# LayerNorm root by Newton steps on VectorE, and the first attention scores ahead of the last block's normalisation, in an eight-core transformer layer

**Profile.** One profiled execution on the slowest core, in us unless ns is written; L12 is line 12 of the kernel. 1 busy time (PEld: TensorE's weight loads), 2 busy tenths in 40 slices (PEclk: granted clock), 3 DMA queues, 4 the chain that ended last, 5 costly groups with the idle time before them and its releaser, 6 DMA issues.

```text
span 1037.6 us, 19876 instructions; the slowest of 8 cores (1025.3 to 1037.6 us)
## 1 busy us (share of the span) xinstructions
PE 872.6 (84%) x6746; PEld 496.6 (48%) x6820; DVE 686.6 (66%) x1042; ACT 552.9 (53%) x876; POOL 357.0 (34%) x399
## 2 busy tenths in 40 slices
PE   0279999887646688687997999999999999999993
PEld 0234444344325577674554555555555555555541
DVE  4345465463436589563797887876866866876786
ACT  1022443435357688684756555555555555555663
POOL 3012023020211111200002665664655655654673
PEclk9999999999977899989998999999999999999996
DMA  9996144240562955912430507006007007000223
GB/s 170 170 203 155 51 111 95 57 111 2 123 126 35 133 68 77 131 26 82 142 102 21 92 2 122 1 11 112 1 1 122 1 1 122 2 1 1 82 82 162
DMA packets 57027, 80.74 MB, mean 78 GB/s; under 512 B 4449, under 2 KB 41569, under 8 KB 56930
## 3 DMA queue, kind: packets, MB, share of 16 engines
q0 software_dynamic: 40512, 41.75, 26.5%
q1 hardware_dynamic: 16418, 37.73, 12.0%
HBM read 99.38 MB, written 8.39 MB: 104 GB/s over the span
## 4 chain that ended last, share of the span: by engine, by line
PE 62%; DVE 11%; DMA 9%; ACT 8%; issue 7%; POOL 1%; another core or an unknown queue 0%; DVEq 0%; ACTq 0%; POOLq 0%; SPq 0%
PE psbig L668 13%; PE psbig L675 13%; PE psbig L689 13%; PE psbig L481 11%; DMA sb_wm<-w_mod 4%; DMA sb_wmS<-w_mod 3%; PE psbig L636 3%; ACT sb_pT L757 3%; PE psbig L564 3%; PE psbig L596 2%; DVE sb_xm L1014 1%; DVE sb_pT L941 1%; DMA sb_bst<-btab 1%; DVE sb_gl L1002 1%; ACT sb_gl L792 1%
## 5 line engine op out<-in xcount | busy, mean ns | idle before, releaser
L1090 POOL TENSOR_TENSOR sb_vl<-sb_vl,sb_v 128x410 f32<-128x410 f32 (+1 forms) x110 | 120.8, 1098 | 283.6 <-DVE sb_vl L1008 283.6
L668 PE MATMUL psbig<-sb_h2T,sb_wupg 128*128 128x412 bf16 (+1 forms) x880 | 172.3, 339 | 1.1 <-DVE sb_gl L1005 1.1
L689 PE MATMUL psbig<-sb_wdn,sb_hid 128*128 128x512 bf16 x663 | 161.2, 384 | 12.3 <-POOL sb_hid L1097 9.1
L675 PE MATMUL psbig<-sb_h2T,sb_wupv 128*128 128x412 bf16 (+1 forms) x880 | 171.1, 337 | 0.0
L481 PE MATMUL psbig<-sb_hT,sb_win 128*128 128x512 bf16 (+3 forms) x655 | 135.0, 360 | 25.2 <-ACT sb_sg L724 4.8
L1097 POOL TENSOR_TENSOR sb_hid<-sb_sl,sb_vl 128x410 bf16<-128x410 f32 (+1 forms) x110 | 133.0, 1209 | 23.1 <-POOL sb_vl L1090 22.8
L757 ACT ACTIVATE sb_pT<-psbig 128x896 bf16<-128x896 f32 (+1 forms) x136 | 117.3, 903 | 36.2 <-PE psbig L596 33.6
L792 ACT ACTIVATE sb_gl<-psbig,sb_fcb,sb_fcw 128x410 f32<-128x410 f32 (+1 forms) x110 | 75.8, 689 | 102.8 <-PE psbig L668 102.8
L668 PEld LDWEIGHTS psbig<-sb_h2T,sb_wupg 128*128 128x128 bf16 x880 | 86.2, 98 | 75.6 <-issue 3.3
L1014 DVE TENSOR_TENSOR sb_xm<-psbig,sb_xm 128x1024 f32<-128x1024 f32 x96 | 116.0, 1216 | 6.8 <-PE psbig L689 6.8
L675 PEld LDWEIGHTS psbig<-sb_h2T,sb_wupv 128*128 128x128 bf16 x880 | 86.0, 98 | 67.3 <-issue 0.2
(11 more groups left out here) (128 smaller groups left out, 1191.3 us busy)
## 6 DMA issues: line engine op xcount, KB each, us to landing
sb_xt<-x SPq DMA_DIRECT2D x19, 512.0 KB, 4.9
sb_wm<-w_mod POOLq DMA_DIRECT2D x16, 512.0 KB, 7.8
sb_xr<-x SPq DMA_DIRECT2D x16, 512.0 KB, 3.7
out<-sb_xm SPq DMA_DIRECT2D x16, 512.0 KB, 2.6
sb_wupg<-w_up POOLq DMA_DIRECT2D x4, 1024.0 KB, 11.4
sb_wupv<-w_up POOLq DMA_DIRECT2D x4, 1024.0 KB, 15.5
sb_wdn<-w_down POOLq DMA_DIRECT2D x4, 1024.0 KB, 19.6
sb_bst<-btab SPq DMA_DIRECT2D x8, 448.0 KB, 8.1
```

Source lines behind the costliest of these rows:

```text
L668: mm = T.matmul(PS[bg][:, 0:no + 2], wupg[s][:, kc, i * 128:(i + 1) * 128], h2T[:, kc, o0:o0 + no + 2], start=(kc == 0), stop=(kc == 7))
L675: mm = T.matmul(PS[bg + 1][:, 0:no + 2], wupv[s][:, kc, i * 128:(i + 1) * 128], h2T[:, kc, o0:o0 + no + 2], start=(kc == 0), stop=(kc == 7))
L689: mm = T.matmul(PS[b0 + half][:, :], hid[:, i, t * 128:(t + 1) * 128], wdn[s][:, i, half * 512:(half + 1) * 512], start=(i == 0), stop=(i ...
L1090: G.tensor_tensor(vl[k][:, 0:no], vl[k][:, 0:no], v2[k][:, 0:no], ALU.add).then_inc(g_va, 1)
```

**Timings so far.**

- median of 3 runs: 1038.77 us (1037.37 to 1084.7)
- profiled execution: 1038.63 us; span of its slowest core 1037.6 us
- spans of the cores: 1025.3 to 1037.6 us
- TensorE matmul busy: 872.6 us (84%)
- VectorE busy: 686.6 us (66%)
- ScalarE busy: 552.9 us (53%)
- GpSimd busy: 357.0 us (34%)
- chain that ended last: TensorE 62%, VectorE 11%, DMA 9%, ScalarE 8%, issue 7%

**Reference program.**

```python
# x (4, 4096, 1024), ctx (4, 256, 1024); one layer
h = modulate(rms_norm(x, g_norm1), sh1, sc1)
q, k, v, a, g = split(h @ w_in, [512, 1024, 1536, 2048])       # w_in (1024, 2560)
y_na = neighbourhood_attention(q, k, v, k_c, v_c)              # 8 heads, 8x16 window + 256 context keys, one softmax
u = a * sigmoid(g)                                             # conformer_conv
u = depthwise_conv(u, conv_w, conv_b)                          # width 31
xc = u - mean(u, -1); var = mean(xc * xc, -1)                  # layer_norm over 512 channels
y_cv = silu(xc * rsqrt(var + 1e-6) * ln_g + ln_b)
x = x + gt1 * (concat(y_na, y_cv) @ w_out)
h2 = modulate(rms_norm(x, g_norm2), sh2, sc2)
gate, val = split(depthwise_conv(h2 @ w_up, ffn_w, ffn_b))     # width 3, 2 x 2816 channels
x = x + gt2 * ((silu(gate) * val) @ w_down)
out = rms_norm(x, g_final)
```

**Patch.**

- The reciprocal root of the variance no longer uses ScalarE's square root and VectorE's reciprocal. VectorE adds epsilon, makes a first guess from the bits of the number read as an integer (-0.5 times the bits plus a constant), and does three Newton steps of three operations each: 11 operations on a 128x410 float tile per block in place of one reciprocal. `convr` becomes three steps of the schedule.
- Convolution steps, `convt` too, are now laid behind the context projections without a halt, so the list of the last block is two steps longer.
- `qprep` 0 and 1 and `qk` 0 and 1 stand ahead of what is left of the last block. Scores from the third on wait on TensorE for the block's last VectorE operation.
- The last block's four chunks have a buffer each, and their swishes (`convy`) come on ScalarE behind score 5.

```diff
-            if g < len(GROUPS) or not (conv and conv[0] and conv[0][0] == "convt"):
-                out += [x for x in conv[:1] if x]
-                conv = conv[1:]
+            out += [x for x in conv[:1] if x]
+            conv = conv[1:]
...
-                    conv += [("conv", b, c) for c in range(4)] + [("convs", b), ("convr", b)] + [("convt", b, c) for c in range(4)]
+                    conv += [("conv", b, c) for c in range(4)] + [("convs", b)] + [("convr", b, i) for i in range(3)] + [("convt", b, c) for c in range(4)]
...
-    out += [x for x in conv if x]
+    out += [("qprep", 0), ("qprep", 1), ("qk", 0), ("qk", 1)] + [x for x in conv if x]
     out += [("modload", 0), ("modload", 1)]
...
-    out += [("qprep", 0), ("qprep", 1), ("qk", 0), ("qk", 1)]
...
+        if n == 3:
+            out += [("convy", NCB - 1, c) for c in range(4)]
...
+        tmL = [sb(r, f"tmL{i}", [128, CN], F32) for i in range(4)]
...
                     if n == 0:
-                        q.wait_ge(v_ln, LN * NCB)
...
+                    if n >= 2:
+                        q.wait_ge(v_ln, LN * NCB)
...
-                elif kind == "convs":
-                    b = step[1]
-                    n = CBLOCKS[b][1]
-                    q.wait_ge(v_init, 2)
-                    q.wait_ge(v_ln, LN * b + 3)
-                    A.activation(rsd[:, 0:n], rsd[:, 0:n], AF.Sqrt, bias=epsT[:, 0:1]).then_inc(a_rsd, 1)
-                elif kind == "convt":
+                elif (kind == "convt" and step[1] < NCB - 1) or kind == "convy":
...
+                    V.tensor_scalar(rsd[:, 0:n], rsd[:, 0:n], EPS, None, ALU.add).then_inc(v_ln, 1)
...
+                    V.tensor_scalar(tm[1].bitcast(I32)[:, 0:n], rsd.bitcast(I32)[:, 0:n], -0.5, 1597463007.0,
+                                    ALU.mult, ALU.add).then_inc(v_ln, 1)
                 elif kind == "convr":
-                    V.reciprocal(rsd[:, 0:n], rsd[:, 0:n]).then_inc(v_ln, 1)
+                    b, i = step[1:]
+                    n, s0 = CBLOCKS[b][1], LN * b + 5 + 3 * i
+                    root = rsd if i == 2 else tm[1]
+                    V.tensor_tensor(tm[0][:, 0:n], tm[1][:, 0:n], tm[1][:, 0:n], ALU.mult).then_inc(v_ln, 1)
+                    V.scalar_tensor_tensor(tm[0][:, 0:n], tm[0][:, 0:n], -0.5, rsd[:, 0:n], ALU.mult, ALU.mult).then_inc(v_ln, 1)
+                    V.scalar_tensor_tensor(root[:, 0:n], tm[0][:, 0:n], 1.5, tm[1][:, 0:n], ALU.add, ALU.mult).then_inc(v_ln, 1)
```

More of the change, by code:

```diff
@@ L8 @@
 BF16 = mybir.dt.bfloat16
+I32 = mybir.dt.int32
 AF = mybir.ActivationFunctionType
@@ L324, in build @@
         r = Region(U4_LO, HI)
+        tmL = [sb(r, f"tmL{i}", [128, CN], F32) for i in range(4)]
+        r = Region(U4_LO, HI)
         wmS = sb(r, "wmS", [128, 8, 2 * D], BF16)
@@ L397, in build @@
             sem("a_" + n) for n in ("c", "cr", "ssq", "q", "sg", "v", "etab")]
-        a_cvb, a_sqb, a_rsd, a_yc, a_ex, a_ssq2, a_std2, a_xn2, a_hh = [
-            sem("a_" + n) for n in ("cvb", "sqb", "rsd", "yc", "ex", "ssq2", "std2", "xn2", "hh")]
+        a_cvb, a_sqb, a_yc, a_ex, a_ssq2, a_std2, a_xn2, a_hh = [
+            sem("a_" + n) for n in ("cvb", "sqb", "yc", "ex", "ssq2", "std2", "xn2", "hh")]
         a_gl, a_vl, a_v2, a_sl, a_ssq3 = [sem("a_" + n) for n in ("gl", "vl", "v2", "sl", "ssq3")]
@@ L439, in build, with tm_of @@
         CBANK = (4, 5, 6, 7)
-        LN = 12
+        def tm_of(b, c):
+            return tmL[c] if b == NCB - 1 else tm[c % 2]
+        LN = 22
         def tm_done(b, c):
-            return LN * b + 4 + 2 * c + 2
+            return LN * b + 14 + 2 * c + 2
         def h_buf(g):
@@ L749, in act @@
                     q.wait_ge(v_ln, tm_done(b, c))
-                    A.activation(yT[:, 4 + c, tok0:tok0 + n], tm[c % 2][:, 0:n], AF.Silu,
+                    A.activation(yT[:, 4 + c, tok0:tok0 + n], tm_of(b, c)[:, 0:n], AF.Silu,
                                  bias=lnbT[:, c:c + 1], scale=lngT[:, c:c + 1]).then_inc(a_yc, 1)
@@ L912, in dve @@
                                            ALU.mult, ALU.subtract).then_inc(v_ln, 1)
-                elif kind == "convr":
-                    b = step[1]
-                    n = CBLOCKS[b][1]
-                    q.wait_ge(a_rsd, b + 1)
-                    V.reciprocal(rsd[:, 0:n], rsd[:, 0:n]).then_inc(v_ln, 1)
+                    q.wait_ge(v_ln, s0 + 3)
+                    V.tensor_scalar(rsd[:, 0:n], rsd[:, 0:n], EPS, None, ALU.add).then_inc(v_ln, 1)
+                    q.wait_ge(v_ln, s0 + 4)
+                    q.wait_ge(a_yc, 4 * b)
+                    V.tensor_scalar(tm[1].bitcast(I32)[:, 0:n], rsd.bitcast(I32)[:, 0:n], -0.5, 1597463007.0,
+                                    ALU.mult, ALU.add).then_inc(v_ln, 1)
+                elif kind == "convr":
+                    b, i = step[1:]
+                    n, s0 = CBLOCKS[b][1], LN * b + 5 + 3 * i
+                    root = rsd if i == 2 else tm[1]
+                    q.wait_ge(v_ln, s0)
+                    V.tensor_tensor(tm[0][:, 0:n], tm[1][:, 0:n], tm[1][:, 0:n], ALU.mult).then_inc(v_ln, 1)
+                    q.wait_ge(v_ln, s0 + 1)
+                    V.scalar_tensor_tensor(tm[0][:, 0:n], tm[0][:, 0:n], -0.5, rsd[:, 0:n], ALU.mult, ALU.mult).then_inc(v_ln, 1)
+                    q.wait_ge(v_ln, s0 + 2)
+                    V.scalar_tensor_tensor(root[:, 0:n], tm[0][:, 0:n], 1.5, tm[1][:, 0:n], ALU.add, ALU.mult).then_inc(v_ln, 1)
                 elif kind == "convt":
@@ L920, in dve @@
                     n = CBLOCKS[b][1]
-                    q.wait_ge(v_ln, LN * b + 4)
+                    q.wait_ge(v_ln, LN * b + 14)
                     q.wait_ge(a_sqb, 4 * b + c + 1)
-                    q.wait_ge(a_yc, 4 * b + c - 1)
-                    V.scalar_tensor_tensor(tm[c % 2][:, 0:n], PS[CBANK[c]][:, 0:n], cbT[:, c:c + 1], mean[:, 0:n],
+                    if b < NCB - 1:
+                        q.wait_ge(a_yc, 4 * b + c - 1)
+                    else:
+                        q.wait_ge(p_cv, 4 * NCB)
+                    V.scalar_tensor_tensor(tm_of(b, c)[:, 0:n], PS[CBANK[c]][:, 0:n], cbT[:, c:c + 1], mean[:, 0:n],
                                            ALU.add, ALU.subtract).then_inc(v_ln, 1)
                     q.wait_ge(v_ln, tm_done(b, c) - 1)
-                    V.tensor_tensor(tm[c % 2][:, 0:n], tm[c % 2][:, 0:n], rsd[:, 0:n], ALU.mult).then_inc(v_ln, 1)
+                    V.tensor_tensor(tm_of(b, c)[:, 0:n], tm_of(b, c)[:, 0:n], rsd[:, 0:n], ALU.mult).then_inc(v_ln, 1)
                 elif kind == "qprep":
```

**Estimate beforehand.** The prediction took the front stage's end as decisive, where TensorE idles 21.25 us ahead of the first scores. Terms -3.2 - 4 + 1 + 5.5 gave about -1 us, with a little less stall 1037 us, range 1027 to 1048.

**Effect.** Change in run time: -0.6%.

| | before | after |
|---|---|---|
| median | 1038.07 us (4 runs) | 1031.62 us (4 runs, 1031.02 to 1032.19) |
| ratio of the runs | | 0.994, 95% interval 0.9923 to 0.9957 |
| span of the profiled slowest core | 1037.6 us (core 2) | 1030.0 us (core 3) |

The account below looks back on a forecast made before the run.

Parts of the forecast that it names:

- the sum: Whole kernel: -3.2 - 4 + 1 + 5.5 = about -1 us, and a little less TensorE stall, for 1037 us.
- The tables start earlier by 4 us: End of the front: the last block's longer list starts the bias tables earlier against the convolution, put at 4 us.
- a little less stall: Elsewhere in the front: TensorE would stall a little less; no size given.
- Root and two table loads, 3.2 us, leave the tables' chain: Between the second and third bias table: removing square root and two table loads on ScalarE saves 3.2 us.
- The Newton operations and ScalarE's relief cancel: Other four blocks: 8.4 us of added VectorE operations each against 3.2 us off ScalarE, counted as zero.
- The slower way that was named: All five blocks: Newton operations delay key copies and transposed tiles by 3 us each, 15 us in all, to 1054 us.
- 8.2 us sooner, then mostly given back: Front's end: first two scores follow the last table 8.2 us sooner; VectorE's chunk work and ScalarE's swishes mostly undo it.
- The four swishes with two table loads: ScalarE's queue, where it is busy without a break: four swishes at 728 ns and two table loads add 5.5 us.
- The third exponential 11 us after the last table, against 10: Start of the scores: third exponential about 11 us after the last bias table, against some 10 before.
- the very number of the sum: VectorE before the third score: third Newton step and eight chunk operations, 11 operations at 0.76 us, 8.4 us.

**Why the prediction was right, and which of its terms were wrong.**

**The main cause.** The gain comes from two more steps per block in the list of work, a side effect of splitting the root in three. Two empty steps behind each block's reciprocal, with no change of arithmetic or of the order of scores, took the kernel to 0.9793 of its time (1019.41 us against 1040.15). The whole change reaches only 0.994, because its other two parts cost time: the Newton arithmetic some 8 us (with the Newton steps in those places and the old order the kernel took 0.9873 of its time, against 0.9793 with the steps empty, 0.8% of 1040 us) and the new order of scores and swishes another 3 to 7 us (0.994 against 0.9873 is 7, the mean times in the traces give 3.4).

**The range held.** 1037 us was predicted, 1027 to 1048, and 1031.62 us measured; within 2% was right. But the sum, about -1 us, was made of terms that were off by more than its result, and they offset each other: the longer list gave some 21 us where 4 were counted, the Newton arithmetic cost 8 where nothing was. That the total came out near is in good part luck.

**"The tables start earlier by 4 us": the term that was mis-sized.** The longer list was counted only at its end, as an earlier start of the bias tables, besides "a little less stall" of TensorE without a number. In the kernel after the tables start 11.2 us sooner. With two empty steps and nothing else the first score's exponential came 19.9 us sooner (296.0 against 315.9). One part is the front itself, where the projections end 9.1 us sooner, 8.0 us of it idle time of TensorE that is gone: before, the fourth block's root on ScalarE fell among the gates, and TensorE waited 2.99 us at once for a tanh behind a square root and two table loads, and it waited for key copies, casts and loads besides. The other part is the tables' place. With the empty steps but the tables kept in their old place the kernel took 0.9884 of its time (12 us), with only the tables' exponentials two steps earlier 0.9924 (8 us). The tables' chain also grew shorter by more than its operations. When the tables start early, each load lands sooner (over all cores 4.9 us on average with the empty steps, against 6.4 before). They then keep clear of the loads of the modulation columns (512 KB each), which start with the last projection: before, the 26 table loads still in flight with one of those took 8.2 us, the other 38 took 5.2. That is read from the traces; no run took those loads away.

**"Root and two table loads, 3.2 us, leave the tables' chain."** With the arithmetic alone changed, that chain shrank from 19.7 to 17.9 us, so by 1.8 us (with the longer list from 14.5 to 13.4, by 1.1); the rest may be time in which ScalarE would have waited for a table's load anyway.

**"The Newton operations and ScalarE's relief cancel": wrong.** The prediction set the Newton operations on VectorE against ScalarE's relief from roots and table loads and counted the two as zero. ScalarE lost 16.6 us of work and VectorE gained 16.5 us, but they are not worth the same in the front. The arithmetic in a single step, without the longer list, made the kernel slower, 1.0066 (about 7 us), and the projections ended 10.8 us later in its trace. VectorE does the gate products, key copies and transposed tiles in program order, and TensorE's three projection banks wait for it. The slower way that was named, Newton operations that delay all five blocks by 3 us each and 15 us in all, was the right mechanism at about twice its size: 7 to 8 us. It was hidden because the list steps gave back some 21 us.

**"8.2 us sooner, then mostly given back": right.** The first two scores were to follow the last table at once, and the chunks and swishes to take most of that back. With square root and reciprocal put back in the kernel after, the first exponential came 8.3 us sooner and the seventh 0.3 us; there three of the last block's four chunks stand ahead of the scores, so only part of the chunks' price is in it. The four swishes with two table loads were put at 5.5 us; between the sixth and seventh exponential the kernel after spends 6.1 us against 0.8 before, so 5.3 us, as foreseen.

**"The third exponential 11 us after the last table, against 10": too small.** It came 15.1 us after (305.3 against 290.2). The tables now end so early that they no longer set the time; the last projection (the projections end at 289.3 us) and VectorE's queue do, where six Newton operations of the last block stand ahead of the first score, 290.22 to 294.65 us in core 3. So the first exponential comes 4.8 us after the last table, not at once. Between scores 1 and 3 the third Newton step and the chunks put 8.4 us (10.3 against 1.9 us), the very number of the sum, but in part by luck: the eleven operations themselves took 7.3 us (298.87 to 306.15), 0.66 us each and not 0.76, and the masking of the first scores ahead of them and the matmuls behind them made up the rest. Scores ahead of the normalisation bring nothing here once the tables are no longer what the scores wait for (the Newton arithmetic in three steps with the old order took 1027.48 us): in this kernel the third score waits for the whole normalisation anyway, and the swishes, which ran beside VectorE's chunks before, stand in ScalarE's queue alone.

**What to carry to other kernels.**

Where one list sets the order of work for all engines, an edit that makes one part's list longer moves everything behind it, and that can outweigh the edit's own arithmetic: test the spacing with empty steps first, then each part alone. Moving work to the engine whose queue the accumulation banks wait for need not be an even trade, even if the busy times are: here 16 us from ScalarE to VectorE made the kernel about 7 us slower. Placing the first operations of a stage ahead helped here only as far as the next ones didn't wait for the work that was pushed back.

**What the runs showed of the hardware.**

- A reciprocal of a 128x410 float tile took VectorE 2714 ns, the Newton steps' operations with two tensor operands 582 to 587 ns, and the two with one tensor in SBUF and constants 375 ns, the one on the bits as integers too. Neither is a rule: the mean (one tensor, which lies in PSUM, and a constant) took 583 ns, and the chunks' first operation (a tensor in PSUM, the mean and a column of constants) 640. Eleven operations in place of one added 3.3 us of busy time a block (16.5 us over five).
- A bias table's load (448 KB) took 5.2 us on average when no load of a modulation column was in flight with it, 8.2 us when one was (kernel before, 38 and 26 loads over the eight cores).
- A switch of ScalarE's functions cost 1283 ns in all 16 places of the kernel before and nothing visible beside it, also where ScalarE had no idle time before the load: exponential, table load and next function stand end to end in the kernel after (the sixth score's exponential starts at 310.06 us and takes 0.81, the load starts at 310.89, the swish at 312.19). The Trainium skill, page "ScalarE: Activation LUTs", section "What ACT_TABLE_LOAD costs", gives about 1283 ns for the load, which the trace bears out, and about 1380 ns of drain for each switch, which it doesn't; the measurement decides.
